# Triangular inverses by doubling: the running inverse kept as a sum in PSUM

### Which function is being tuned?

```python
for i in range(DEPTH):                       # 4 layers
    xp, xs = macaron_half(xp, *fa), macaron_half(xs, *fa)
    # RWKV-7: a recurrence over tokens and heads (16 heads of 64)
    def step(S, inp):
        r_t, w_t, k_t, v_t, a_t, b_t = inp
        sa = jnp.einsum('bhvk,bhk->bhv', S, a_t)
        S = S * w_t[:, :, None, :] + sa[..., None] * b_t[:, :, None, :] + v_t[..., None] * k_t[:, :, None, :]
        return S, jnp.einsum('bhvk,bhk->bhv', S, r_t)
    # gated DeltaNet: chunks of 64 tokens (8 heads of 128)
    a_mat = bc[..., :, None] * jnp.einsum('nbhid,nbhjd->nbhij', kc, kc) * decay_strict + jnp.eye(L, dtype=q.dtype)
    sol = lax.linalg.triangular_solve(a_mat, rhs, left_side=True, lower=True, unit_diagonal=True)
    xp, xs = xp + mp, xs + ms
    xp, xs = macaron_half(xp, *fb), macaron_half(xs, *fb)
```

### Which lines change?

N loses its diagonal, and so do the masks `first64` and `block1` to `block5`, so that Y at each level holds only the new blocks. X and XT then are not computed anew at each level: the products with Y are added to what the PSUM bank holds since level 0 (`start=False`). For that, level 0 writes X and XT into the bank, by a second set of matmuls against the identity in each group, and reads its operand from `Yc` (`gcY`), where VectorE now puts masked N plus the identity. ScalarE's first copy takes both halves of the bank, as its later ones do.

```diff
--- before.py
+++ after.py
@@ -53,10 +53,10 @@
     m64, n64 = m % RC, np.arange(RC)[None, :]
     put("ident64", m64 == n64)
     put("causal64", np.concatenate([n64 >= m64, n64 > m64], 1))
-    put("first64", (n64 == m64) | (n64 == m64 + 1) & (n64 % 2 == 1))
+    put("first64", (n64 == m64 + 1) & (n64 % 2 == 1))
     for i in range(1, LADDER):
         b = 2 ** i
-        put(f"block{i}", (m64 == n64) | (m64 // b == n64 // b + 1) & (m64 // b % 2 == 1))
+        put(f"block{i}", (m64 // b == n64 // b + 1) & (m64 // b % 2 == 1))
     half, tm, tn = m64 // NS, m64 % NS, n64 % NS
     own = (tm // DEC_T == tn // DEC_T) & (tn >= tm + (n64 >= NS))
     put("causal4", own)
@@ -1157,9 +1157,12 @@
                     after(inv_start)
                     for q in range(4):
                         hp = 4 * g + q
-                        for r in HALVES:
-                            last = nc.tensor.matmul(bank[X_BANK[g]][r, 128 * q:128 * q + 64], both[r, hp, 1, :], ident64[r],
-                                                    start=True, stop=True)
+                        for w in range(2):
+                            for r in HALVES:
+                                xt = Yc[r, hp, :]
+                                last = nc.tensor.matmul(bank[X_BANK[g]][r, 128 * q + 64 * w:128 * q + 64 * w + 64],
+                                                        ident64[r] if w else xt, xt if w else ident64[r],
+                                                        start=(q == 0 and w == 0), stop=False, skip_group_check=True)
                     last.then_inc(inv_raw, 1)
                 for l in range(1, LADDER):
                     for g in range(2):
@@ -1189,7 +1192,8 @@
                                 for r in HALVES:
                                     y, xt = Yc[r, hp, :], both[r, hp, 1, :]
                                     last = nc.tensor.matmul(bank[X_BANK[g]][r, 128 * q + 64 * w:128 * q + 64 * w + 64],
-                                                            y if w else xt, xt if w else y, start=True, stop=True)
+                                                            y if w else xt, xt if w else y,
+                                                            start=False, stop=(l == LADDER - 1), skip_group_check=True)
                         last.then_inc(inv_raw, 1)
 
             def chunk_rhs(c, g):
@@ -1751,9 +1755,12 @@
                     after(gtok_ready)
                     after(inv_start)
                     for hp in range(4):
-                        for r in HALVES:
-                            last = nc.tensor.matmul(bank[X_BANK[g]][r, 128 * hp:128 * hp + 64], gcX[g][r, hp, 1, :], ident64[r],
-                                                    start=True, stop=True)
+                        for w in range(2):
+                            for r in HALVES:
+                                xt = gcY[g][r, hp, :]
+                                last = nc.tensor.matmul(bank[X_BANK[g]][r, 128 * hp + 64 * w:128 * hp + 64 * w + 64],
+                                                        ident64[r] if w else xt, xt if w else ident64[r],
+                                                        start=(hp == 0 and w == 0), stop=False, skip_group_check=True)
                     last.then_inc(inv_raw, 1)
                 if p:
                     gdn_read(0)
@@ -2031,10 +2039,7 @@
                     for l in range(LADDER - 1):
                         for g in range(2):
                             after(inv_raw)
-                            if l == 0:
-                                nc.scalar.copy(both[:, 4 * g:4 * g + 4, 0], bank[X_BANK[g]][:, :].rearrange("p (c w n) -> p c w n", w=2, n=64)[:, :, 0]).then_inc(inv_ready, 1)
-                            else:
-                                nc.scalar.copy(both[:, 4 * g:4 * g + 4].rearrange("p c w n -> p (c w n)"), bank[X_BANK[g]][:, :]).then_inc(inv_ready, 1)
+                            nc.scalar.copy(both[:, 4 * g:4 * g + 4].rearrange("p c w n -> p (c w n)"), bank[X_BANK[g]][:, :]).then_inc(inv_ready, 1)
                         if c and l == 0:
                             for g in range(2):
                                 chunk_solve(g)
@@ -2262,10 +2267,7 @@
                             turned(0)
                         for g in range(2):
                             after(inv_raw)
-                            if l == 0:
-                                nc.scalar.copy(gcX[g][:, :, 0], bank[X_BANK[g]][:, :].rearrange("p (h w n) -> p h w n", w=2, n=64)[:, :, 0]).then_inc(inv_ready, 1)
-                            else:
-                                nc.scalar.copy(gcX[g].rearrange("p h w n -> p (h w n)"), bank[X_BANK[g]][:, :]).then_inc(inv_ready, 1)
+                            nc.scalar.copy(gcX[g].rearrange("p h w n -> p (h w n)"), bank[X_BANK[g]][:, :]).then_inc(inv_ready, 1)
                         if p and l in (0, 3):
                             queried(l // 3)
                         if not p and l == 0:
@@ -2543,9 +2545,8 @@
                         if k % 2:
                             dve.wait_ge(chunk_a_ready, 4 * NCHUNK * j + 4 * c + k + 1)
                             heads = slice(2 * k - 2, 2 * k + 2)
-                            nt = amat[c % 2][:, heads, 0, 64:128]
-                            link(TT(nt, nt, ident64.unsqueeze(1).broadcast_to([128, 4, 64]), ALU.add))
-                            TT(both[:, heads, 1], nt, first64.unsqueeze(1).broadcast_to([128, 4, 64]), ALU.mult).then_inc(inv_start, 1)
+                            link(TT(Yc[:, heads], amat[c % 2][:, heads, 0, 64:128], first64.unsqueeze(1).broadcast_to([128, 4, 64]), ALU.mult))
+                            TT(Yc[:, heads], Yc[:, heads], ident64.unsqueeze(1).broadcast_to([128, 4, 64]), ALU.add).then_inc(inv_start, 1)
                     for l in range(1, LADDER):
                         for g in range(2):
                             after(invy_raw)
@@ -2957,8 +2958,8 @@
                         link(TT(gcN[c % 2], gram[:, :, 1], gcE[c % 2], ALU.mult))
                         TT(gcQK[c], gram[:, :, 0], gcE[c % 2], ALU.mult)
                         link(TT(gcN[c % 2], gcN[c % 2], gcMask[c], ALU.mult))
-                        link(TT(gcN[c % 2], gcN[c % 2], heads4(ident64), ALU.add))
-                        TT(gcX[c % 2][:, :, 1], gcN[c % 2], heads4(first64), ALU.mult).then_inc(inv_start, 1)
+                        link(TT(gcY[c % 2], gcN[c % 2], heads4(first64), ALU.mult))
+                        TT(gcY[c % 2], gcY[c % 2], heads4(ident64), ALU.add).then_inc(inv_start, 1)
                     if p:
                         read(0)
                     for l in range(1, LADDER):
```

### What did one profiled run look like?

One profiled execution on the slowest core, in us unless ns is written; L12 is line 12 of the kernel. 1 busy time (PEld: TensorE's weight loads), 2 busy tenths in 40 slices (PEclk: granted clock), 3 DMA queues, 4 the chain that ended last, 5 costly groups with the idle time before them and its releaser, 6 DMA issues.

```text
span 3042.3 us, 64001 instructions
## 1 busy us (share of the span) xinstructions
PE 2905.1 (95%) x28541; PEld 2708.2 (89%) x28541; DVE 1681.6 (55%) x2501; ACT 1170.9 (38%) x1748; POOL 257.9 (8%) x343
## 2 busy tenths in 40 slices
PE   8998999999999997999999898999999999999998
PEld 7996778799999985999999888799999967887997
DVE  5646353666565546665564673456566455545654
ACT  4433222344444324543443553144444342224442
POOL 1010001200000102000000011300000100021001
PEclk9999999899999998999999899899999999998998
DMA  7442401254653745344644332264554523013541
GB/s 253 145 141 100 154 30 31 60 168 133 201 162 127 243 167 184 125 153 150 192 143 140 127 119 82 63 193 140 175 169 131 167 99 112 30 35 79 171 134 61
DMA packets 333703, 402.33 MB, mean 132 GB/s; under 512 B 14778, under 2 KB 287567, under 8 KB 333069
## 3 DMA queue, kind: packets, MB, share of 16 engines
q1 hardware_dynamic: 320912, 355.99, 36.3%
q0 software_dynamic: 12592, 43.45, 4.9%
HBM read 384.83 MB, written 14.57 MB: 131 GB/s over the span
## 4 chain that ended last, share of the span: by engine, by line
PE 90%; DVE 6%; ACT 2%; DMA 1%; issue 1%; POOL 0%; SPq 0%; ACTq 0%; DVEq 0%; POOLq 0%
PE banks L882 22%; PE banks L884 21%; PE banks L883 21%; PE banks L915 2%; PE banks L1191 2%; PE banks L1030 2%; PE banks L973 1%; PE banks L995 1%; PE banks L1170 1%; PE banks L1147 1%; PE banks L1232 1%; PE banks L1274 1%; PE banks L1129 1%; ACT work L2037 1%; DVE h L2380 1%
## 5 line engine op out<-in xcount | busy, mean ns | idle before, releaser
L882 PE MATMUL banks<-h_hi,w_hi 128*128 128x288 f32 x2816 | 838.0, 298 | 7.2 <-DVE h_lo L2387 6.4
L2395 DVE TENSOR_TENSOR w_lo<-ring,w_hi 128x2048 fp32r<-128x2048 f32 (+1 forms) x304 | 611.2, 2011 | 412.4 <-ACT w_hi L1958 412.3
L883 PE MATMUL banks<-h_hi,w_lo 128*128 128x288 f32 x2816 | 831.9, 295 | 0.0
L884 PE MATMUL banks<-h_lo,w_hi 128*128 128x288 f32 x2816 | 829.1, 294 | 0.0
L1958 ACT CAST w_hi<-ring 128x2048 fp32r<-128x2048 f32 (+1 forms) x304 | 511.4, 1683 | 592.8 <-PE banks L884 555.8
L882 PEld LDWEIGHTS banks<-h_hi,w_hi 128*128 128x128 f32 x2816 | 528.5, 188 | 10.4 <-issue 5.7
L884 PEld LDWEIGHTS banks<-h_lo,w_hi 128*128 128x128 f32 x2816 | 531.4, 189 | 0.0
L883 PEld LDWEIGHTS banks<-h_hi,w_lo 128*128 128x128 f32 x2816 | 529.7, 188 | 0.4
L882 PE MATMUL banks<-hid_hi,w_hi 128*128 128x288 f32 x1408 | 416.1, 296 | 0.0
L883 PE MATMUL banks<-hid_hi,w_lo 128*128 128x288 f32 x1408 | 415.4, 295 | 0.0
L884 PE MATMUL banks<-hid_lo,w_hi 128*128 128x288 f32 x1408 | 414.3, 294 | 0.0
(11 more groups left out here) (571 smaller groups left out, 4329.8 us busy)
## 6 DMA issues: line engine op xcount, KB each, us to landing
ring<-in_ffn_w_gate SPq DMA_DIRECT2D x88, 1024.0 KB, 5.4
ring<-in_ffn_w_up SPq DMA_DIRECT2D x88, 1024.0 KB, 8.0
ring<-in_ffn_w_down SPq DMA_DIRECT2D x64, 768.0 KB, 4.6
ring<-in_ffn_w_down SPq DMA_DIRECT2D x64, 640.0 KB, 5.8
ring<-in_rwkv_w_rkv SPq DMA_DIRECT2D x24, 1024.0 KB, 7.3
ring<-in_gdn_w_in SPq DMA_DIRECT2D x16, 1024.0 KB, 6.6
ring<-in_attn_w_qkv SPq DMA_DIRECT2D x12, 1024.0 KB, 7.4
ring<-in_rwkv_w_o SPq DMA_DIRECT2D x8, 1024.0 KB, 6.2
```

What stands on the lines that cost most here:

```text
L882: nc.tensor.matmul(out, w_hi_k, x_hi_k, start=start, stop=False)
L883: nc.tensor.matmul(out, w_lo_k, x_hi_k, start=False, stop=False)
L884: return nc.tensor.matmul(out, w_hi_k, x_lo_k, start=False, stop=stop)
L2395: nc.vector.tensor_tensor(w_lo[e][:, 0:k, :], raw, w_hi[e][:, 0:k, :], ALU.subtract).then_inc(w_lo_ready, 1)
```

### What were the times without the change?

| | |
|---|---|
| median of 3 runs | 3049.95 us (3043.91 to 3052.07) |
| profiled execution | 3043.91 us, span 3042.3 us |
| TensorE matmuls (PE) | 2905.1 us busy, 95% |
| TensorE weight loads (PEld) | 2708.2 us, 89% |
| VectorE (DVE) | 1681.6 us, 55% |
| ScalarE (ACT) | 1170.9 us, 38% |
| GpSimd (POOL) | 257.9 us, 8% |
| mean granted clock of TensorE | 0.967 of full speed |
| chain that ended last | PE 90%, DVE 6%, ACT 2%, DMA 1%, issue 1% |

### What was predicted before the run?

The prediction took the chain of waits, mostly on TensorE at the inverses, as the bound. Added level 0 work of 6.9 us (later RWKV chunks), 1.4 (first chunks) and 0.9 (DeltaNet) made 9.2 us, giving 3059.2 us, range 3052 to 3065.

### Did it help?

Run time went up by 0.51%.

| | before | changed |
|---|---|---|
| first comparison, median (range) | 3050.8 us (3043.91 to 3053.07) | 3067.29 us (3061.59 to 3073.62) |
| ratio, 95% interval | | 1.0051 (1.0032 to 1.0069) |
| again on another chip, median | 3053.4 us (3046.3 to 3056.61) | 3068.09 us (3060.04 to 3070.98) |
| ratio, 95% interval | | 1.0047 (1.0032 to 1.0062) |
| profiled execution: span, mean granted clock | 3042.3 us, 0.967 | 3063.8 us, 0.962 |

A forecast was written before the change was run, and what follows sets the result against it.

The forecast's parts named there:

- Nothing goes away from level 1 on: From level 1 the ladder keeps its matmuls, masks and copies; VectorE still runs two operations of the same size per group.
- The matmuls cost 0.94 us in each later RWKV chunk: Chunks 1 to 3: both groups stand back to back on the chain, eight more level 0 matmuls each, 0.94 us added.
- The second group's longer copy delays level 1 by 0.21 us: RWKV chunks: ScalarE's first copy takes 585 ns in place of 372; the second group's delays level 1 by 0.21 us.
- The case against: Level 1's waits have slack that hides the copies: 7.5 us left, 3057.5 us; chance of ending within 0.3% 0.47.
- The same 1.15 us in the last chunk of a layer: Chunks 1 to 3 of both RWKV layers, the last included: six at 1.15 us make 6.9 us.
- In the first chunk of a layer only the second group shows: RWKV chunk 0: the first group runs while VectorE prepares the second; two chunks at 0.47 + 0.21 make 1.4 us.
- In DeltaNet 0.47 us in each pass: Both DeltaNet passes: only the second group is on the chain, other matmuls hide the copy; two at 0.47, 0.9 us.
- The sum of 9.2 us: Whole kernel: 6.9 us in later RWKV chunks, 1.4 in first chunks, 0.9 in DeltaNet passes; 9.2 us, 0.30%.
- 3059.2 us, 3052 to 3065: Time of the whole changed kernel: 3059.2 us predicted, with a range of 3052 to 3065.
- Nearly even chances of within and beyond 0.3%: Whole kernel: within 0.3% 0.47, slower 0.49, faster 0.04, as the likeliest sum sits on the bound.

The follow-up runs named there:

- a delay alone: Kernel before plus four small ScalarE copies ahead of the second group's first copy in each RWKV chunk, no matmul added: 3061.55 us, ratio 1.0020.

### Why was the prediction wrong in its time, and which of its steps held?

The change keeps the running inverse X and its transpose as a sum in PSUM. The main cause of the slowdown is the work that this adds at level 0, the first step of each inverse: a second set of eight 64x64 matmuls in each of 20 groups, so that the transpose too is in the bank, and a copy of 512 columns in place of 256. A kernel with only this added work, which sums nothing, has the same chunk as the changed one, 31.13 us where the kernel before has 30.03 us, and on one chip took 3066.55 us where the changed kernel took 3068.09 us and the kernel before 3053.4 us.

- **Nothing goes away from level 1 on: right.** The summing matmuls read 218 ns at minimum and median, as the ones that wrote the bank anew; VectorE has 2501 instructions in both kernels.
- **The matmuls cost 0.94 us in each later RWKV chunk, on the chain: right.** They cost 0.90 us (a chunk of 30.93 us with the matmuls alone). The price of 0.47 us for a group does not quite follow from the row that was named, 0.99 us for the matmuls of two groups: its half is 0.50 us, and 0.45 us was measured.
- **The second group's longer copy delays level 1 by 0.21 us: right.** The chunk is another 0.20 us longer with it. The case against, that the copies hide, did not come about in RWKV.
- **The same 1.15 us in the last chunk of a layer: not always.** The four chunks between two others are 1.10 us longer. The last chunks were 1.01 and 2.68 us longer in the first profiles, the second with TensorE at 0.50 of its clock for some 3 us inside the chunk, and 1.47 and 1.41 us in the second profiles, at the full clock.
- **In the first chunk of a layer only the second group shows, 0.68 us: right.** It was 0.68 and 0.70 us.
- **In DeltaNet 0.47 us in each pass, with the copy hidden: right within 0.1 us, in part by luck.** It was 0.56 and 0.45 us. But in both kernels TensorE stood at its lower clock at level 0 of the first pass, where the row grew by 0.91 us (0.94 to 1.85 us) and only 0.56 us arrived at the end of the pass. With the added matmuls alone, where the low stretch lay later in the pass, the pass took 22.76 us in place of 21.09 us.
- **The sum of 9.2 us: somewhat low.** The chain is 10.5 us longer in the first pair of profiles and 9.7 us in the second, and the kernels differ by 10.1 us when read at one mean clock.
- **3059.2 us, 3052 to 3065: wrong.** The first comparison gave 3067.29 us. The step that failed is the last one, from the sum to the time: 9.2 us was added to 3049.95 us, a median of three executions, and TensorE's time at its lower clock was a term put at nothing, in this base, in the difference and in the range. The base: the profile beside it is of the fastest of the three, with a mean granted clock of 0.967; over 52 other executions the kernel before has a median of 3054.7 us and a mean clock of 0.9622, with single ones from 3043.17 to 3064.31 us. On that base 9.2 us gives 3063.9 us, inside the range. The difference: within the first comparison the base was hardly off, 3050.8 us over six executions, and still the two kernels were 16.5 us apart, and 14.7 us in the second comparison, where the clocks were 0.0015 apart; at one clock it is 10.1 us. The range: executions of the changed kernel with mean clocks between 0.958 and 0.966 took from 3051.19 to 3074.31 us. How the 16.5 us divide between the added work and the clock is not known, as the clocks of five of the six executions of the kernel before are not listed.
- **Nearly even chances of within and beyond 0.3%: fair at one clock.** Two comparisons gave 1.0051 and 1.0047 with both intervals above 1.003, but 10.1 us is 0.33%, close to the bound as the prediction said.

Where the clock made most of the difference between the two profiles can be pointed at: the sample tokens' part behind an RWKV recurrence, where 256 small matmuls follow a wait for VectorE. In the profile of the kernel before TensorE stood at 0.50 of its clock there for 10.2 us, in that of the changed kernel for 30.7 us. The pieces of the chain in that part (start, length, instruction) in the kernel before:

```profile
536.71 10.56 PE banks L1274 x256
...
547.98 3.44 PE banks L1284 x64
...
552.08 1.17 PE banks L1284 x32
553.91 1.17 PE banks L1284 x32
555.75 1.17 PE banks L1284 x32
```

and in the changed kernel:

```profile
538.29 12.99 PE banks L1278 x256
551.99 3.70 PE banks L1288 x64
556.35 2.00 PE banks L1288 x32
559.01 2.00 PE banks L1288 x32
561.67 2.00 PE banks L1288 x32
```

The same five pieces take 17.5 us and 22.7 us. This is not shown to be the change's own doing: the kernel before, profiled again, had the long stretch behind layer 0 and the short one behind layer 3, and the changed kernel's first profile had the long one behind layer 0 alone. Whether the change makes low stretches more frequent stays open. Its mean clock over 22 executions is lower by 0.0007 ± 0.0005, worth 1 to 2 us of the 11.7 us between the means. The profiles lean towards it and are few: the long stretch stood in 1 of 4 places in the kernel before, in 3 of 4 in the changed one, in 2 of 4 with level 0's work alone, in 0 of 2 with the added matmuls alone and in 2 of 2 with a delay alone. The stretch of some 3 us inside a layer's last chunk stood in 0 of 4, 1 of 4, 2 of 4, 0 of 2 and 2 of 2 of these places.

### What carries over to other kernels?

Summing into PSUM saves nothing when the product that is summed has the same size as the product that it replaces; it then costs the work of putting the starting value into the bank, and that work is priced from the rows of the same instruction in the same place. Before a sum of 0.3% is added to a time, the time needs its own spread: a mean clock beside each execution tells whether three of them were typical. A difference of the size of the clock's wandering is read from the chain, between two marks in a stretch where the granted clock is 1.00, and not from the end.

### What did the runs show of the hardware?

How long TensorE's clock stayed low went with when it fell. In eight profiles of five kernels, two RWKV layers each, the clock fell to 0.50 between 1.1 and 4.3 us after the start of the same run of 256 matmuls. In the seven cases where it fell within 1.9 us it stayed low for 27.3 to 30.7 us; in eight of the nine where it fell later, for 10.2 to 13.7 us (and 27.3 us in the one left, which fell at 3.4 us). From the start of those matmuls to the output projection it took 53.6 to 55.5 us in the long cases and 47.7 to 52.1 us in the short ones. Both lengths stood in one and the same kernel; whether the kernel has a part in which of them comes is open. The Trainium skill, "TensorE: Matmul & The Clock Gate", Part 1, says of a kernel's start that the number of matmuls which run at the lower clock varies from run to run of one kernel. In the middle of this one the traces agree, with 10.2 us and 30.7 us in two profiles of the unchanged kernel at the same place; what sets the length is not shown.

Small ScalarE copies took less together than their rows add up to: four of 32 columns, 198 ns each at the median, took 0.45 us together on the chain.
